# A 512-token decoder trunk on one core: NSA's compressed attention taken out of the per-head loop and set between projection units

**Trace summary.** The page is one execution under the profiler, slowest core; times in us unless marked ns, Lnnn a source line. Parts: engine busy times, 40 slices in busy tenths (PEclk is TensorE's granted clock), DMA queues, the critical chain, the costliest instruction groups (busy, mean ns, idle before and its releaser), DMA issues.

```text
span 2745.3 us, 39239 instructions
## 1 busy us (share of the span) xinstructions
PE 2537.1 (92%) x13668; PEld 2083.5 (76%) x13668; DVE 1573.6 (57%) x3570; ACT 1171.4 (43%) x2447; POOL 111.2 (4%) x187
## 2 busy tenths in 40 slices
PE   1999899889999989999999989998999998999998
PEld 1776777778887868888887677786888886888886
DVE  3545886667277454554236788675736755555523
ACT  1434655455264452222233566554625545322222
POOL 3000000000000110000010000000000011000000
PEclk8876999999999989999999999998999998999999
DMA  4221112212313312333323211221131240133332
GB/s 81 79 83 31 32 40 62 66 50 62 93 46 102 99 32 61 97 94 96 100 60 92 73 32 32 70 74 43 53 95 52 77 131 25 53 99 92 98 98 73
DMA packets 343369, 194.04 MB, mean 71 GB/s; under 512 B 29277, under 2 KB 338641, under 8 KB 342577
## 3 DMA queue, kind: packets, MB, share of 16 engines
q1 hardware_dynamic: 340512, 178.02, 22.5%
q0 software_dynamic: 2704, 14.03, 2.0%
HBM read 184.69 MB, written 7.34 MB: 70 GB/s over the span
## 4 chain that ended last, share of the span: by engine, by line
PE 78%; DVE 10%; ACT 4%; issue 4%; DMA 2%; POOL 1%; DVEq 0%; POOLq 0%; ACTq 0%; SPq 0%
PE acc L1072 60%; PE o_acc L1072 5%; PE turn L1237 3%; PE scores L1072 3%; PE scores L1128 2%; ACT w_hi L732 2%; DVE ring L1670 1%; PE scores L1222 1%; DVE q_tile L1619 1%; DVE w_lo L1492 1%; DVE p_lo L1591 1%; PE scores L1223 1%; DMA head_sink<-in_swa_sinks_dram 1%; DVE ring L1693 1%; DMA w_f<-in_w_out_dram 1%
## 5 line engine op out<-in xcount | busy, mean ns | idle before, releaser
L1492 DVE TENSOR_TENSOR w_lo<-w_f,w_hi 128x1024 fp32r<-128x1024 f32 x336 | 411.5, 1225 | 542.5 <-ACT w_hi L732 541.9
L1072 PE MATMUL acc<-h_hi,w_hi 128*128 128x512 f32 x1712 | 699.5, 409 | 13.3 <-DVE w_lo L1492 6.0
L1072 PE MATMUL acc<-h_hi,w_lo 128*128 128x512 f32 x1712 | 684.7, 400 | 0.0
L1072 PE MATMUL acc<-h_lo,w_hi 128*128 128x512 f32 x1712 | 684.0, 400 | 0.0
L732 ACT ACTIVATE w_hi<-w_f 128x1024 fp32r<-128x1024 f32 x336 | 353.4, 1052 | 266.9 <-PE acc L1072 255.4
L1072 PEld LDWEIGHTS acc<-h_hi,w_hi 128*128 128x128 f32 x1712 | 331.4, 194 | 73.6 <-issue 8.5
L1072 PEld LDWEIGHTS acc<-h_hi,w_lo 128*128 128x128 f32 x1712 | 330.5, 193 | 69.9
L1072 PEld LDWEIGHTS acc<-h_lo,w_hi 128*128 128x128 f32 x1712 | 331.7, 194 | 57.5
L785 ACT ACTIVATE p_hi<-turn 128x256 fp32r<-128x256 f32 (+4 forms) x416 | 163.8, 394 | 345.8 <-PE turn L1237 345.0
L1591 DVE TENSOR_TENSOR p_lo<-turn,p_hi 128x256 fp32r<-128x256 f32 (+4 forms) x416 | 180.8, 435 | 109.8 <-ACT p_hi L785 107.4
L862 ACT ACTIVATE ring<-ring,neg_max 128x256 f32<-128x256 f32 (+4 forms) x416 | 208.6, 502 | 60.0 <-DVE neg_max L1670 58.9
(11 more groups left out here) (268 smaller groups left out, 3887.1 us busy)
## 6 DMA issues: line engine op xcount, KB each, us to landing
w_f<-in_ffn_w_in_dram SPq DMA_DIRECT2D x88, 512.0 KB, 3.8
w_f<-in_w_gate_dram SPq DMA_DIRECT2D x64, 512.0 KB, 3.6
w_f<-in_w_in_dram SPq DMA_DIRECT2D x62, 512.0 KB, 3.9
w_f<-in_w_branch_dram SPq DMA_DIRECT2D x32, 512.0 KB, 3.5
w_f<-in_ffn_w_out_dram SPq DMA_DIRECT2D x32, 512.0 KB, 3.7
w_f<-in_w_out_dram SPq DMA_DIRECT2D x16, 512.0 KB, 3.7
w_f<-in_ffn_w_out_dram SPq DMA_DIRECT2D x16, 384.0 KB, 3.2
x_spill<-trunk POOLq DMA_DIRECT2D x2, 2048.0 KB, 7.7
```

The source lines that it names most:

```text
L1072: ins = nc.tensor.matmul(dst, a, b, start=(n == 0 and not added), stop=(n == count - 1))
L1492: nc.vector.tensor_tensor(w_lo[:, u % 2, :], w_f32[:, u % 2, :], w_hi[:, u % 2, :].bitcast(F32), ALU.subtract).then_inc(w_ready, 1)
```

**Starting point.**

- median of three runs: 2717.6 us
- profiled execution, its own time: 2747.16 us
- its span: 2745.3 us
- mean granted TensorE clock: 0.948
- TensorE matmul busy (92%): 2537.1 us
- VectorE busy (57%): 1573.6 us
- ScalarE busy (43%): 1171.4 us
- in the chain that ended last: TensorE, VectorE, ScalarE: 78%, 10%, 4%

**Task.**

```python
kc = nsa_compress(k_c, cidx, cmp_w[0], cmp_pe[0])      # 31 blocks of 32 tokens, one key per block
vc = nsa_compress(v_c, cidx, cmp_w[1], cmp_pe[1])
...
s = einsum('bqhgd,bchd->bqhgc', qn, kc) * scale
s = s - slopes * abs(pq - pc)
p = softmax(where(cvis, s, NEG_INF)) * cvis
o_c = einsum('bqhgc,bchd->bqhgd', p, vc)
...
return gates[..., 0:1] * o_c + gates[..., 1:2] * o_s + gates[..., 2:3] * o_w
```

**Modification.** The CMP pass is gone as a pass. Its scores, softmax and products are done in two batches, one for each key group: 4 heads by 4 token tiles by 32 keys make one PSUM bank of 128x512, and one softmax of 16 rows per partition runs over it. The apply multiplies the transposed probabilities of four heads by a block-diagonal arrangement of the values, two heads in one product of 512 columns. The pieces stand at the middle of dense units: scores of group 0 in the ninth NSA projection unit, the rest in the first five gate 0 units, which are no longer filler of an attention pass. The halves of all 8 query heads are staged once (four in `q_tile`, four in spare columns of `v_hi` and `v_lo`) and used by all three attentions; SEL and WIN stage no queries. SEL's keys and values are split during gate units 3 and 4. GpSimd zeroes the first chunk of `y_hi` and `y_lo`, which hold the block-diagonal values. Core of the diff:

```diff
-CMP = Pass("cmp", grouped=True, slopes=True, gate=0, filler=whole("gate0")[:5])
-SEL = Pass("sel", grouped=True, slopes=True, gate=1, filler=whole("gate0")[5:] + whole("swa")[:2])
+GATES_AHEAD = 5
+SEL = Pass("sel", grouped=True, slopes=True, gate=1, filler=whole("gate0")[GATES_AHEAD:] + whole("swa")[:2])
...
+        def query_half(h):
+            if h < GROUP:
+                return q_tile[:, h, :].rearrange("p (t n) -> p t n", t=NT)
+            v, c = (v_hi, h - GROUP + 1) if h < H - 1 else (v_lo, 1)
+            return v[:, :, c * P:(c + 1) * P]
...
# ScalarE
+            def gates_ahead(l):
+                for k in range(GATES_AHEAD):
+                    next_unit(l, "gate0", k, 0)
+                    if k == 0:
+                        act.wait_ge(w_used, unit_at(l, UB["nsa"] + len(NSA_AT) - 1, 0) + 3)
+                        stage_nsa(l, 2)
+                        stage_nsa(l, 3)
+                        block_values(l)
+                        compressed_high(l, 0)
+                    if k == 1:
+                        compressed_out(l, 0)
+                    if k == 2:
+                        compressed_exps(l, 1)
+                    if k == 3:
+                        group_keys(l, SEL, PJ_K["sel"])
+                        compressed_high(l, 1)
+                    if k == 4:
+                        value_turns(l, "v_sel", 1, P, NT)
+                        compressed_out(l, 1)
+                    evac(l, "gate0", k, 0, 0, wide[:, k, :], func=ACT.Tanh, scale=0.5)
...
# TensorE
+            def compressed_scores(l, b):
+                for i in range(NT):
+                    for g in range(GROUP):
+                        h = GROUP * b + g
...
+                        at = (i * GROUP + g) * NCP
+                        for m, part in enumerate((k_hi, k_lo)):
+                            ins = nc.tensor.matmul(scores[b][:, at:at + NCP], query_half(h)[:, i, :],
+                                                   part[:, b, 0:NCP], start=(m == 0), stop=(m == 1))
+                ins.then_inc(cmp_scored, 1)
...
+            def apply_compressed(l, b):
+                pe.wait_ge(turn_ready, l * NTN + (TB["cmp"] + b + 3))
+                for m in range(2):
+                    for n in range(3):
+                        product(o_acc[m][:, :], [v[:, b, m, :] for v in (vd_hi, vd_lo)],
+                                [p[:, b, :] for p in (p_hi, p_lo)], n, 3, cmp_applied)
...
-                attend(l, CMP, (block_values, 1))
-                attend(l, SEL, (chunk_values("v_sel", PJ_V["sel"]), 1))
+                for k in range(GATES_AHEAD):
+                    unit_terms(l, "gate0", k, 0, 0, 12, h_rhs)
+                    if k == 0:
+                        block_values(l)
+                        turn_compressed(l, 0)
+                    if k == 1:
+                        apply_compressed(l, 0)
+                        compressed_scores(l, 1)
+                    if k == 3:
+                        turn_compressed(l, 1)
+                    if k == 4:
+                        chunk_values("v_sel", PJ_V["sel"])(0, 1)
+                        pe.wait_ge(cmp_out, 2 * KVH * l + 2)
+                        apply_compressed(l, 1)
+                    unit_terms(l, "gate0", k, 0, 12, 24, h_rhs)
+                attend(l, SEL, (lambda first, last: None, 0))
...
# VectorE
+            def gates_ahead(l):
+                for k in range(GATES_AHEAD):
+                    next_unit(l, "gate0", k, 0)
+                    if k == 0:
+                        stage_nsa(l, 2)
+                        stage_nsa(l, 3)
+                        block_values(l)
+                        compressed_rest(l, 0)
+                    if k == 1:
+                        compressed_shift(l, 1)
+                    if k == 2:
+                        compressed_divide(l, 1)
+                    if k == 3:
+                        group_keys(l, SEL, PJ_K["sel"])
+                        compressed_rest(l, 1)
+                    if k == 4:
+                        value_turns(l, "v_sel", 1, P, NT)
```

More of the change, by code:

```diff
@@ L41 @@
 KVH = 2
+GROUP = H // KVH
 XH = 4
@@ L160, in __init__ @@
         self.steps = NT * heads
-        self.ahead = 24 if name == "cmp" else 12
+        self.ahead = 12
         self.rate = -(-(24 * len(filler) - self.ahead) // self.steps) if filler else 0
@@ L191, in tiles @@
     def tiles(self, i):
-        k0, w = self.keys(i)
-        return (1, w) if w < P else (w // P, P)
+        w = self.keys(i)[1]
+        return w // P, P
     def slope(self, h):
@@ L400, in build @@
         cmp_keys = sem("cmp_keys")
+        keys_ready = sem("keys_ready")
+        vd_zero = sem("vd_zero")
+        cmp_scored = sem("cmp_scored")
+        cmp_biased = sem("cmp_biased")
+        cmp_min = sem("cmp_min")
+        cmp_shifted = sem("cmp_shifted")
+        cmp_exped = sem("cmp_exped")
+        cmp_sum = sem("cmp_sum")
+        cmp_inverse = sem("cmp_inverse")
+        cmp_gated = sem("cmp_gated")
+        cmp_probs = sem("cmp_probs")
+        cmp_applied = sem("cmp_applied")
+        cmp_out = sem("cmp_out")
         rope = sem("rope")
@@ L647, in _ @@
             for c in range(4):
-                pool.memset(evac_scale[0:HD, 0, c:c + 1], -(HD ** -0.5) / CMP.slope(2 * c))
-                pool.memset(evac_scale[HD:P, 0, c:c + 1], -(HD ** -0.5) / CMP.slope(2 * c + 1)).then_inc(s_scale, 1)
+                pool.memset(evac_scale[0:HD, 0, c:c + 1], -(HD ** -0.5) / SEL.slope(2 * c))
+                pool.memset(evac_scale[HD:P, 0, c:c + 1], -(HD ** -0.5) / SEL.slope(2 * c + 1)).then_inc(s_scale, 1)
             pool.wait_ge(s_scale, 5)
@@ L709, in _ @@
                                              cmp_pe[rows, pe0:pe0 + CMP_LEN - 1:2]).then_inc(pairs_pe, 1)
-                pool.wait_ge(head_done, l * NHD + (HB["cmp"] + 1 + CREDIT))
+                pool.wait_ge(w_used, unit_at(l, UB["nsa"] + len(NSA_AT) - 1, 0) + 3)
+                for half in (y_hi, y_lo):
+                    pool.memset(half[:, 0, :].bitcast(F32), 0.0).then_inc(vd_zero, 1)
+                pool.wait_ge(head_done, l * NHD + (HB["sel"] + 1 + CREDIT))
                 pool.dma_start(x_spill, trunk[:, :, :]).then_inc(x_saved, 16)
@@ L793, in group_keys, with stage_nsa @@
             def group_keys(l, ps, key_chunk=None):
-                keys = NCP if ps is CMP else S
-                act.wait_ge(scored, l * (4 * NHD) + 4 * HB[ps.name] + 4 * NT)
+                keys = S if ps else NCP
+                act.wait_ge(scored, l * (4 * NHD) + (4 * HB[ps.name] if ps else 0) + 4 * NT)
+                if ps is SEL:
+                    act.wait_ge(cmp_scored, KVH * (l + 1))
                 for kv in range(KVH):
                     for half in range(2):
-                        src = kg32[:, kv, :] if ps is CMP else proj[kv * HD:(kv + 1) * HD, key_chunk, :]
+                        src = proj[kv * HD:(kv + 1) * HD, key_chunk, :] if ps else kg32[:, kv, :]
                         ins = nc.scalar.activation(k_hi[half * HD:(half + 1) * HD, kv, 0:keys], src, ACT.Copy)
                 ins.then_inc(kg_high, 1)
+            def stage_nsa(l, n):
+                wait_chunk_read(act, l, "nsa", 2 + n)
+                for h in (2 * n, 2 * n + 1):
+                    own = SEL.half(h)
+                    ins = nc.scalar.activation(query_half(h)[own],
+                                               proj[own, n, :].rearrange("p (t c) -> p t c", t=NT), ACT.Copy)
+                ins.then_inc(q_high, 1)
             def stage_queries(l, ps, n):
@@ L868, in high @@
                     act.wait_ge(applied, st + (s + 1))
+                    if ps is SEL and s == 0:
+                        act.wait_ge(cmp_applied, 2 * KVH * (l + 1))
                     turn_high_part(l, ps.name, 0, s, p_hi[0:rows, s % 2, 0:n * P],
@@ L884, in attend @@
                     next_unit(l, *ps.filler[0], 0)
-                if ps is not CMP:
+                if ps is not SEL:
                     if ps.grouped:
                         group_keys(l, ps, key_chunk)
-                    stage(0)
-                value_turns(l, *values)
+                    if items:
+                        stage(0)
+                    value_turns(l, *values)
                 for s in range(ps.steps + 6):
-                    for n in range(2 if ps is CMP else 1, items):
+                    for n in range(1, items):
                         if ps.staged_at(n) == s:
@@ L954, in _ @@
                                              ACT.Tanh, scale=0.5).then_inc(ng_tanh, 1)
-                    if k == 7:
+                    if k == 6:
+                        stage_nsa(l, 0)
+                        stage_nsa(l, 1)
                         act.wait_ge(cmp_keys, 2 * l + 1)
-                        group_keys(l, CMP)
+                        group_keys(l, None)
                     if k == 8:
[L959 to L962, removed]
+                        compressed_exps(l, 0)
+                gates_ahead(l)
```

(97 more changed lines are left out.)

86 lines of the change are left out of this document (60 added, 26 removed).

**Estimate beforehand.** TensorE's small products were taken to bound the compressed pass. Per layer, 17 us saved less 6 of stalls plus 13 from staging gives 24, 48 for two: about 2670 us; about 12 of clock gives 2658, 8 in 10 between 2622 and 2694.

**After the run.** The kernel now needs 2.6% less time.

The kernel after took 2660.94 us (median of four runs, 2658.14 to 2670.07) against 2719.85 us before (four runs, 2715.46 to 2743.19): 59 us less, or 0.978 as the quotient of the two medians; the ratio on record is 0.9744, 95% interval 0.969 to 0.9798. Over all comparisons 25 of the 48 runs of the kernel before took 2712 to 2727 us at a mean granted clock of about 0.96, 20 took 2736 to 2752 us at about 0.95, and three 2763 to 2771 us at about 0.94; the two repeats of the kernel before, among the experiments, say what differs. The profiled execution before (2747.16 us) was of the second kind, three of the four runs behind the median of the first. The profiled execution after took 2658.14 us.

The account below looks back on a forecast made before the run.

Parts of the forecast that it names:

- The pass drops from 52 to 35 us.: Compressed pass, per layer: 22 us of dense work stays, added products bring it to 35 us instead of 52, saving 17.
- The new pieces were put at 13 us: Compressed pieces, per layer: 64 score products and 10 transposes (10 us) plus 12 apply products of 512 columns (3 us).
- TensorE's small products bind: Old compressed pass: TensorE bounds it with small products; six take 0.85 us of each 1.54 us step.
- priced at no more than 0.14 us: New compressed pieces on TensorE: each of 64 score products and 10 transposes takes at most 0.14 us, 10 us together.
- 6 us of stalls a layer from weights behind the softmax pieces.: Gate units: the next unit's weights wait behind softmax pieces on ScalarE and VectorE, costing 6 us per layer.
- 13 us a layer from staging in the two following passes.: SEL and WIN: query staging (10 us) leaves and SEL's key copies (4 us for both passes) move ahead; 13 us counted.
- Some 12 us of a clock loss in layer 0.: Layer 0's compressed pass: half clock in the profile; denser work may return some 30 us, about 12 counted.

**Why the forecast came out right, and which of its steps did not.**

The forecast was 2658 us and 2661 were measured, a gain of 59 us. **The main cause:** the 32-step compressed pass, which held TensorE for 55 us a layer around 22 us of dense products, is replaced by two batches set between dense units, 10.7 us of products and 3.4 us of lower clock behind them, so that the stretch up to the next pass shrinks by 22.3 us a layer; queries staged once shorten the two following passes by 7.3 us a layer more. Twice 29.6 us is the measured gain. Two undoings show that the placing and the staging count: the same batched pieces placed behind one another cost 37 us of the gain (2697.8 us), and staging queries per pass again 27 us (2688.0 us), of which 22 lie in the parts that the staging touches.

**"The pass drops from 52 to 35 us."** Right in size: 17 us were forecast, and about 19 of the 22.3 us are the pass, the rest being the wait of 3.5 us at the next pass's first score. The new pieces were put at 13 us and cost 14, but 3.4 of these are a fall of the clock that the sum did not have: behind each batch of 32 score products it was granted at 0.51 over 3.5 us, with TensorE busy throughout. The reason given, that TensorE's small products bind, was half of it. With three of the six small products of each step left out of the old pass, an undisturbed step fell from 1.54 to 1.31 us, but the pass only from 54.8 to 51.2, as TensorE's wait for the divisions rose from 2.5 to 5.6 us. The old pass was held by small products and, close behind, by a softmax round trip of every step; the change removes both.

A product of 32 columns was priced at no more than 0.14 us; in the batch they start 0.11 us apart (TensorE's order of time in the kernel after, layer 0):

```profile
150.34 0.26 PE L1376 MATMUL scores<-k_hi,q_tile 128*128 128x32 f32 x1
150.45 0.26 PE L1376 MATMUL scores<-k_lo,q_tile 128*128 128x32 f32 x1
```

That is half the price of a dense product of 512 columns (0.23 us) for a sixteenth of its columns. The Trainium skill (TensorE: Matmul & The Clock Gate, section on LDWEIGHTS) puts a weight load at its columns over 1.2, in ns, whatever the rows: for the 128 columns of queries here an estimate of 107 ns. The measured 0.11 us from start to start agrees with it at a granted clock of 1.0; in the run with the pieces behind one another, at 0.5, the same products started 0.21 us apart, twice the estimate, and there the measurement decides. That the weight load sets the spacing was not tested by a run.

**"6 us of stalls a layer from weights behind the softmax pieces."** This step failed: the trace of after has no wait of TensorE in these gate units, in either layer, and 20.00 us of 20 busy. It put the split of the next unit's weights behind the softmax pieces; in the code and in the trace the split of a unit stands ahead of the pieces of the unit before it. VectorE's order of time in the kernel after, layer 1:

```profile
1452.01 1.23 DVE L1637 TENSOR_TENSOR w_lo<-w_f,w_hi 128x1024 fp32r<-128x1024 f32 x1 [0.40 <-ACT w_hi L757]
...
1458.95 1.23 DVE L1637 TENSOR_TENSOR w_lo<-w_f,w_hi 128x1024 fp32r<-128x1024 f32 x1 [0.94 <-ACT w_hi L757]
```

The first is gate unit 1's, ready at 1453.24 where TensorE came to it at 1457.03; the second is unit 2's, ready at 1460.18 and wanted at 1469.03. VectorE's whole normalising of 16 rows per partition is a few long operations. The last of them, in the old pass per head and tile and in the new one per group, both in layer 1 (shortest/median/longest ns, first and last start):

```profile
L1693 DVE TENSOR_SCALAR ring<-ring,over_sum,coef x32: 300/300/302, 1507.8 to 1558.8; 128x32 f32<-128x32 f32 x32
```

```profile
L1802 DVE TENSOR_TENSOR ring<-ring,cmp_over x2: 693/694/694, 1448.8 to 1473.2; 128x512 f32<-128x512 f32 x2
```

Thirty-two times 0.300 us became twice 0.694: 9.6 us against 1.4. The Trainium skill (Perfetto Trace Analysis, section "Optimizing Scalar/DVE Operations") says that each instruction of these engines carries a fixed overhead, and that larger operations can help where the engine is saturated. The two rows, of two kinds of operation, agree on the overhead: 16 times the elements took 2.3 times as long. VectorE was not saturated here (6.67 us of 10 busy in the old pass of layer 1); what the fewer operations shorten is the round trip that TensorE waited for.

**"13 us a layer from staging in the two following passes."** A little high: 7.3 us in the passes and 3.5 us at their start, 10.8. The mechanism is shown: with staging put back in the kernel after, TensorE's wait for the divisions in these passes rose from 6.2 to 11.7 us, they took 167.3 us instead of 158.3, and 1.7 us more were lost ahead of them. Alone, in the kernel before, staging once gave about 17 us for two layers, less than the 27 it costs to undo.

**"Some 12 us of a clock loss in layer 0."** The measured gain holds none of it. By their times and mean clocks, 23 of 48 runs of the kernel before ran the compressed pass at half clock in one layer or both. Over all 48 that adds 14 us to the mean (2732.0 us against 2718.3 for the other 25), close to the forecast, but three of the four runs behind the median were without it. The kernel after shows no such long stretch in its trace, and its four runs lie at 2658 to 2670 us. The 12 us that were counted here and not found stand against the 12 us (two layers of 6) of stalls that were counted and not found, and the smaller misses of the other two terms cancel as well (2 us a layer too low, 2 too high). So the mechanism was right in the main, but that the total came within 3 us was luck.

The rule of the Trainium skill (TensorE: Matmul & The Clock Gate, "What's actually happening"), that the throttled clock is the default and activity releases it, fits the undoing with the pieces behind one another: around its waits of 3.6 and 5.3 us the clock was granted at 0.57 over 15 us. In two other places the clock was down while TensorE had no gap, in the old pass (0.50 with 50.00 of 50 us busy) and behind the new batches (0.51 with 3.50 of 3.5 us); there the measurements decide.

**What to carry to other kernels.**

An attention pass with very few keys is not small on the path: its price here was the number of products and of round trips, not the columns. Batch its rows over heads and tiles into one bank and one softmax, and then spread the pieces between dense units, so that each piece is ready before TensorE gets to it; batching without spreading kept only 20 us, a third of the gain, and staging the queries once gave about 17 us by itself in the kernel before, so that the batch as such brought little until it was spread (no run has the batch without the shared staging). Where several passes use the same staged operand, look for spare columns and stage it once, above all if the staging engine is the one that the passes wait for.

**What was not expected of the hardware.**

The old pass ran at either clock, as the same instructions: 54.8 us at 1.00 or 86.8 us at 0.50. Of three traces one had the stretch at 0.50 in both layers and two in layer 0 alone; by their times 23 of 48 runs had it. In the traced stretches at 0.50 (1.2 GHz) TensorE had no idle time (50.00 of 50 us), in those at 1.00 (2.4 GHz) it had some (32.83 of 35 us busy); it stayed at its level either way until the pass was over, and from 0.50 it rose only in the 12 dense products behind the pass. With three of the six small products of each step left out, none of ten runs had the time or the mean clock of a long stretch. What decides the level at the start is open: in the profiled run both layers' passes begin with the same wait of 1.31 us for a weight split, and the clock fell behind it in layer 0 and not in layer 1. The new batches show the fall on a small scale: 32 products of 32 columns at 1.00 without a gap, and then, behind all four batches in the trace, seven or eight dense products that start 0.43 us apart instead of 0.23. A median of few runs of such a kernel depends on chance by about 20 us: in three comparisons it was 2719.9, 2722.3 and 2737.9 us.
